# State-space stage: the first query tile goes ahead of the first turned input matrices, and one tile fewer follows the second half's chunk inputs

## The chip, the cores and the metric

The kernel runs on one core of a Trainium2 chip. The metric is the device time of one execution in microseconds (us). The core has five engines that run side by side and meet only at semaphores: TensorE (PE, with its weight loads shown as PEld), VectorE (DVE), ScalarE (ACT), GpSimd (POOL) and SyncE (SP, which here only issues transfers). Sixteen DMA engines move data for all queues.

## The reference, cut to what matters

One layer of a hybrid backbone over 640 tokens (512 latent, 128 context), width 1024, float32. The normalised input is projected to retention, attention and state-space inputs and gates (`h @ p['w_in']`); three branches read these, and a mixture of experts follows. The state-space branch is this, in each direction:

```
bu = jnp.einsum('gpi,blgi->blgp', b_bar, u)
_, xs = lax.associative_scan(_linear_combine, (a_seq, bu), axis=1, reverse=reverse)
y = jnp.einsum('gop,blgp->blgo', c_c, xs).real
```

with 32 groups of 16 channels and 64 complex states each, and `b_bar`, `a_seq` made from the layer's parameters. All of it, and the projections, must be computed before the retention stage starts.

## The kernel before, in words

The program is written engine by engine, and each engine runs its instructions in program order. Stage 0, which the change touches, computes two things at once: the state-space branch, which needs all engines in a long chain, and 33 **projection tiles**, plain products on PE that fill PE's time while the chain is elsewhere. The stage ends in a barrier that all five engines join (`phase_end`); nothing of the retention stage is issued before it.

The tuple `ORDER` (lines 601 to 603) sets the order of stage 0. A name with 0 or 1 is a step of the chain for the first or second half of the groups; a bare number is so many projection tiles. PE, ACT and DVE each walk through the same `ORDER`: PE computes (`steps`, `tiles`), ACT takes results out of PE's banks, and DVE has only the chain's steps. The steps, in order:

- `begin`: normalisation, modulation, and the projection of the state-space input `u`.
- `F0`, `F1`: DVE multiplies the input matrices by powers of the state factor into the buffers `FP` (`cmul`, lines 1758 to 1763), for the forward and then the backward direction; PE turns them (line 649, sixteen transposes into two banks), and ACT copies the turned matrices out (line 1434). `FP` is used for both directions, so DVE begins the backward product only when ACT has copied the forward ones: `dve.wait_ge(f_done, 2 * hf + 1)`. Between the two products DVE does `backward_powers` (lines 1959 to 1964).
- `K`: DVE computes output powers (the same lines), PE the lag kernels (line 798), DVE collects them, and POOL copies them into place with eight transfers inside the chip's memory (line 2678, "toeplitz transfers" below).
- `U`: PE turns the chunked input (line 809).
- `V`: PE computes the chunk inputs (line 821). DVE takes them over only when the toeplitz transfers have landed (`dve.wait_ge(toe_in, ...)`), and then does the **state work**: scan and rotations in both directions, ending at line 2054. For the second half it also computes rotations, which POOL does for the first.
- `Y0`, `Y1`, `out`: PE's outputs (lines 834 and 843), which need the state work; `params` prepares the second half.

The projection tiles, numbered 0 to 32 in the order in which they are computed, are of three sizes. Tiles 0 to 7 are queries (line 690): four pairs of a wide tile, 128x512, and a narrow one, 128x128. Tiles 8 to 27 are 128x512 each (line 673, four weight blocks of five tiles: retention keys, values and gate, attention queries). Tiles 28 to 32 are 128x256 (attention keys and values, one weight block). Each tile is eight products (sixteen rows of the trace where nothing is missing, since each float32 product stands there twice). Tiles go to PE banks 6 and 7 in turn, and ACT empties them (lines 1469, 1477, and lines 1475 to 1480 with sums of squares for the attention tiles).

Weight blocks of the projection alternate between two slots. SP issues the load of a block when the last tile of the block two before it has been computed (line 1258). So the load for tiles 28 to 32 (1 MB) is issued when tile 22, the last of the retention gate, is done.

```
for step in ORDER:
    if isinstance(step, int):
        tiles(step)
    else:
        steps[step[0]](step[1])
```

Of the kernel before, what the change touches and what calls it, by code (L numbers as in the profile page):

```python
# [46 lines left out]
def build(nc, a, STOP=99):  # L47
# [72 lines left out]
    U = r.take(GH_, NC)  # L120
# [3 lines left out]
    V = r.take(2, 2, GPH, SC)  # L124
# [466 lines left out]
    for j, (which, q, last_tile) in enumerate(WEIGHTS):  # L591
# [6 lines left out]
    LOADED_BEFORE = [16 * len(range(j, len(WEIGHTS), RING)) for j in range(RING)]  # L598


    ORDER = (("begin", 0), ("F0", 0), 1, ("F1", 0), 2, ("K", 0), 2, ("U", 0), 2, ("V", 0), 5, ("Y0", 0), 1,
             ("Y1", 0), ("out", 0), ("params", 1), 5, ("F0", 1), 1, ("F1", 1), 2, ("K", 1), 1, ("U", 1), 1, ("V", 1), 9, ("Y0", 1), 1,
             ("Y1", 1), ("out", 1))
    ROT_STEPS = 4 + 6 * 6
    PROJ_TILES = 8 + 5 * NT
    assert sum(x for x in ORDER if isinstance(x, int)) == PROJ_TILES

# [17 lines left out]
    def _(pe):  # L625
# [227 lines left out]
        def turn_outputs_s5(hf):  # L853
            sca.all_emptied(pe)
            Y = S[0:NC, :].rearrange("c (t f) -> c t f", t=Q)
            for kb in range(2):
                for th in range(2):
                    out = sca.open(pe)
                    for j in range(4):
# [6 lines left out]
                     out=turn_outputs_s5)  # L866
        for step in ORDER:
            if isinstance(step, int):
# [503 lines left out]
    def _(act):  # L1372
# [88 lines left out]
        def tiles(count):  # L1461
            for _ in range(count):
# [15 lines left out]
                else:  # L1478
# [6 lines left out]
                     out=turn_outputs_s5)  # L1485
        for step in ORDER:
            if isinstance(step, int):
# [239 lines left out]
    def _(dve):  # L1727
# [329 lines left out]
        def final_states(hf):  # L2057
# [7 lines left out]
                     K=lag_kernels, U=turn_U, V=chunk_inputs, Y0=none, Y1=final_states, out=none)  # L2065
        for step in ORDER:
            if not isinstance(step, int):
# [900 lines left out]
```

## Time and profile before

| | |
|---|---|
| time, median of 3 runs | 1292.4 us (1289.39 to 1293.4) |
| the profiled execution: time / span of its instructions | 1289.23 us / 1287.5 us |
| PE busy | 1197.3 us (93%) |
| DVE busy | 547.4 us (43%) |
| ACT busy | 217.6 us (17%) |
| POOL busy | 221.2 us (17%) |
| mean granted TensorE clock | 0.970 of full speed |

The span runs from the first instruction to the last. Busy time is a sum over stages with different limits, so what an edit in stage 0 is worth has to be read from stage 0, which ends about 357 us into the span. The granted clock has two levels here, full (2.4 GHz) and half (1.2 GHz); a mean between them is a mix.

### The profile page before, as it was taken

The numbers are of one execution on the slowest core, as the hardware profiler recorded it, in microseconds if no ns is written. First come the engines' busy times: TensorE is split into PE (matmuls) and PEld (weight loads), VectorE is DVE, ScalarE is ACT, GpSimd is POOL, SyncE is SP. The second block draws the span as 40 slices with busy tenths as digits, with TensorE's granted clock in tenths as the row PEclk, the third lists the DMA queues.
The fourth block names the chain that finished last, engine by engine and source line by source line (L and its number), as shares of the span: only waits on it lengthen the run. The fifth ranks groups of instructions, "written<-read, shape, count | busy, mean of one in ns | idle before, by whom it ended". The sixth has DMA issues, their size and how long they took to land. (4 is left out here: it accounts for less than half of the span.)

```text
span 1287.5 us, 15066 instructions
## 1 busy us (share of the span) xinstructions
PE 1197.3 (93%) x5900; PEld 585.5 (45%) x5900; DVE 547.4 (43%) x1255; ACT 217.6 (17%) x533; POOL 221.2 (17%) x329
## 2 busy tenths in 40 slices
PE   3989999999988999999999999999879998999993
PEld 2446564464856544444444444445543343343331
DVE  5585728749445313323312322434781321121246
ACT  3121021103352222222210000101101000001001
POOL 3029100010089330000000123320120000000030
PEclk9899998999999999999999999999799998999997
DMA  9432410140310181101203467662189999999982
GB/s 322 165 127 22 88 66 21 66 66 1 131 52 21 66 306 53 66 3 63 66 0 132 163 215 273 206 251 84 46 306 362 401 372 370 388 372 388 399 305 85
DMA packets 94158, 221.73 MB, mean 172 GB/s; under 512 B 7464, under 2 KB 9272, under 8 KB 93568
## 3 DMA queue, kind: packets, MB, share of 16 engines
q1 hardware_dynamic: 78000, 173.37, 37.5%
q0 software_dynamic: 14128, 41.01, 10.6%
q10 hardware_dynamic: 1952, 6.31, 1.2%
q8 instruction: 49, 0.80, 0.3%
q14 instruction: 29, 0.24, 0.1%
HBM read 190.19 MB, written 28.38 MB: 170 GB/s over the span
## 5 line engine op out<-in xcount | busy, mean ns | idle before, releaser
L886 PE MATMUL banks<-wring,HT 128*128 128x512 f32 x480 | 216.6, 599 | 0.0
L1126 PE MATMUL banks<-REG 128*32 128x512 f32 x1008 | 177.3, 596 | 0.0
L673 PE MATMUL banks<-wring,HT 128*128 128x512 f32 (+1 forms) x400 | 159.7, 559 | 0.5 <-ACT REG L1442 0.5
L1019 PE MATMUL banks<-wring,REG 128*128 128x512 f32 x320 | 139.4, 594 | 1.5 <-DVEq L433 1.5
L886 PEld LDWEIGHTS banks<-wring,HT 128*128 128x128 f32 x480 | 88.1, 191 | 95.7 <-issue 93.3
L673 PEld LDWEIGHTS banks<-wring,HT 128*128 128x128 f32 x400 | 76.3, 193 | 78.4 <-issue 75.3
L1019 PEld LDWEIGHTS banks<-wring,REG 128*128 128x128 f32 x320 | 60.1, 190 | 78.2 <-issue 76.1
L1126 PE MATMUL banks<-wring,REG 128*32 128x512 f32 x432 | 80.8, 624 | 3.6 <-DMA REG<-w_gate 3.6
L1126 PEld LDWEIGHTS banks<-REG 128*32 128x32 f32 x1008 | 47.3, 110 | 67.1 <-issue 67.1
L1041 PE MATMUL banks<-wring,REG 128*128 128x512 f32 x160 | 69.7, 593 | 0.0
L2138 DVE TENSOR_REDUCE REG<-banks 128x1 f32<-128x640 f32 (+1 forms) x40 | 26.8, 712 | 72.5 <-PE banks L960 72.5
L649 PE MATMUL banks<-ident,REG 128*128 128x128 f32 x250 | 38.3, 308 | 20.5 <-ACT REG L1412 7.7
L1126 PE MATMUL banks<-HT,REG 128*32 128x512 f32 x288 | 56.5, 593 | 0.0
L2144 DVE COPY REG<-banks 128x640 f32<-128x640 f32 (+1 forms) x40 | 26.9, 713 | 54.3 <-PE banks L970 54.3
L649 PEld LDWEIGHTS banks<-ident,REG 128*128 128x128 f32 x250 | 32.2, 159 | 32.7 <-ACT REG L1412 7.9
L2435 DVE SCALAR_TENSOR_TENSOR REG<-HT,banks 128x512 f32<-128x512 f32 x13 | 8.9, 688 | 88.5 <-ACT HT L1655 88.3
L1041 PEld LDWEIGHTS banks<-wring,REG 128*128 128x128 f32 x160 | 30.0, 190 | 35.4 <-issue 35.4
L1512 ACT ACTIVATE REG<-banks 128x512 f32<-128x512 f32 x30 | 17.8, 595 | 158.8 <-PE banks L886 158.8
L1122 PE MATMUL banks<-REG 128*128 128x512 f32 x96 | 42.6, 597 | 1.4 <-ACT REG L1662 1.4
L2462 DVE TENSOR_TENSOR REG<-banks,REG 128x512 f32<-128x512 f32 x24 | 16.6, 692 | 58.0 <-PE banks L1126 32.7
L752 PE MATMUL banks<-wring,HT 128*128 128x512 f32 x80 | 39.6, 653 | 1.4 <-DVE HT L1906 1.4
L1126 PEld LDWEIGHTS banks<-wring,REG 128*32 128x32 f32 x432 | 21.2, 115 | 38.1 <-issue 38.1
(406 smaller groups left out, 1516.6 us busy)
## 6 DMA issues: line engine op xcount, KB each, us to landing
wring<-w_in SPq DMA_DIRECT2D x11, 2048.0 KB, 7.7
REG<-w_down SPq DMA_DIRECT2D x10, 2048.0 KB, 18.1
REG<-w_gate SPq DMA_DIRECT2D x9, 2048.0 KB, 24.1
HT<-w_ada SPq DMA_DIRECT2D x8, 2048.0 KB, 8.6
REG<-w_up SPq DMA_DIRECT2D x8, 2048.0 KB, 20.6
wring<-w_up SPq DMA_DIRECT2D x7, 2048.0 KB, 16.7
scratch_x<-REG POOLq DMA_DIRECT2D x17, 512.0 KB, 10.4
wring<-w_gate SPq DMA_DIRECT2D x4, 2048.0 KB, 17.7
```

The source lines that it names most:

```text
L649: last = nc.tensor.transpose(out[:, P * j:P * j + P], src, ident[:])
L673: last = mm(out[:, 0:cols], HT[:, k, P * t:P * t + P], w[:, k, 0:cols], start=k == 0, stop=k == KD - 1)
L752: last = mm(outs[t], HT[:, k, P * t:P * t + P], w[:, k, :], start=k == 0, stop=k == KD - 1)
L886: last = mm(chan.bank(), HT[:, k, P * (i % NT):P * (i % NT) + P], gate[1][:, k, :], start=k == 0, stop=k == KD - 1)
L1019: last = mm(out, x[:, k, P * t:P * t + P], w[:, k, :], start=k == 0, stop=k == 3)
L1041: last = mm(out, MERT[:, k, P * t:P * t + P], out_w[n][1][:, k, :], start=k == 0, stop=k == KD - 1)
L1122: last = mm(out, columns(k), ws[0][:, k, cols], start=k == 0, stop=k == ks - 1)
L1126: last = mm(out[js, :], columns(k)[:, js], ws[j == 3][:, k, cols], start=k == 0, stop=k == ks - 1)
L1512: chan.give(A(TG[GATE_ORDER[i // NT]][:, i % NT, :], src, ACT.Tanh, scale=0.5))
L2138: V_.tensor_reduce(AMAX[:, half:half + 1], flat[:, 1024 * half:1024 * half + P * n], AX.X, ALU.max, negate=True).then_inc(s_max[half], 1)
L2144: cp(PT[half][:, 0:n, P * b:P * b + P], flat[:, 1024 * half:1024 * half + P * n].rearrange("p (c q) -> p c q", c=n)).then_inc(pt_ready[hal ...
L2462: done(tt(OUT[:, n % 2, ns], banks[:, 5 + half, :], GAIN[:, ns], ALU.mult))
```

## The change

One number 1 is put between `begin` and `F0` of the first half, and the 9 after `V` of the second half becomes 8. The tiles keep their own order, so tile 0 moves ahead of `F0`, and every later tile up to number 23 moves one gap earlier. No instruction is added or removed.

```
-    ORDER = (("begin", 0), ("F0", 0), 1, ("F1", 0), 2, ("K", 0), 2, ("U", 0), 2, ("V", 0), 5, ("Y0", 0), 1,
-             ("Y1", 0), ("out", 0), ("params", 1), 5, ("F0", 1), 1, ("F1", 1), 2, ("K", 1), 1, ("U", 1), 1, ("V", 1), 9, ("Y0", 1), 1,
+    ORDER = (("begin", 0), 1, ("F0", 0), 1, ("F1", 0), 2, ("K", 0), 2, ("U", 0), 2, ("V", 0), 5, ("Y0", 0), 1,
+             ("Y1", 0), ("out", 0), ("params", 1), 5, ("F0", 1), 1, ("F1", 1), 2, ("K", 1), 1, ("U", 1), 1, ("V", 1), 8, ("Y0", 1), 1,
              ("Y1", 1), ("out", 1))
```

On PE, from the end of `begin` to `K` of the first half (752: projection of `u`; 649: turned input matrices, sixteen transposes each for `F0` and `F1`; 690: query tiles; 798: lag kernels), `-` being before and `+` after:

```order
 L752 MATMUL banks<-wring,HT 128x512 x24
-L649 MATMUL banks<-ident,REG 128x128 x16
 L690 MATMUL banks<-HT,wring 128x512 x8
 L649 MATMUL banks<-ident,REG 128x128 x16
 L690 MATMUL banks<-HT,wring 128x128 x8
+L649 MATMUL banks<-ident,REG 128x128 x16
 L690 MATMUL banks<-HT,wring 128x512 x8
+L690 MATMUL banks<-HT,wring 128x128 x8
 L798 MATMUL banks<-REG 16x128 x64
```

The wide tile 0 now stands before `F0`; between `F0` and `F1` stands the narrow tile 1 where the wide tile 0 was; and between `F1` and `K` a wide and a narrow tile, where there were a narrow and a wide one.

On ACT, at the same place (1426: copies of the projected `u`; 1434: copies of turned input matrices; 1469: copies of query tiles):

```order
 L1426 ACTIVATE REG<-banks 128x512 x5
-L1434 ACTIVATE REG<-banks 128x512 x4
 L1469 ACTIVATE REG<-banks 128x512
 L1434 ACTIVATE REG<-banks 128x512 x4
 L1469 ACTIVATE REG<-banks 128x128
+L1434 ACTIVATE REG<-banks 128x512 x4
 L1469 ACTIVATE REG<-banks 128x512
```

The copies of `F0`, on which DVE's backward product waits, now come after the copy of tile 0.

On PE around `V` of the second half (821: chunk inputs; 673: projection tiles; 834: the first outputs, which need the state work):

```order
 L673 MATMUL banks<-wring,HT 128x512 x8
 L821 MATMUL banks<-REG 64x80 x64
-L673 MATMUL banks<-wring,HT 128x512 x40
+L673 MATMUL banks<-wring,HT 128x512 x32
 L673 MATMUL banks<-wring,HT 128x256 x32
 L834 MATMUL banks<-REG 80x128 x2
```

Eight tiles, four of them wide, stand between the chunk inputs and the outputs, where there were nine with five wide ones. The row ahead of 821 reads alike in both, but it was tile 22 and is now tile 23; tile 22 has moved into the gap between `K` and `U`. The instructions of DVE, POOL and SP keep their order.

## Rows read from the trace of the kernel before

**Rows 1.** Spans and granted clock of the core.

```profile
core 0: 1287.5 us, clock 0.970
```

**Rows 2.** PE in order of time, first half: start, duration, then idle before and its releaser.

```profile
81.75 1.04 PE L649 MATMUL banks<-ident,REG 128*128 128x128 f32 x8
...
84.30 7.03 PE L690 MATMUL banks<-HT,wring 128*128 128x512 f32 x16
94.26 3.64 PE L649 MATMUL banks<-ident,REG 128*128 128x128 f32 x16 [2.92 <-DVEq L1953]
...
138.98 2.05 PE L690 MATMUL banks<-HT,wring 128*128 128x128 f32 x16
140.87 27.63 PE L673 MATMUL banks<-wring,HT 128*128 128x512 f32 x64
168.82 0.64 PE L834 MATMUL banks<-REG 128*80 128x128 f32 x4 [0.32 <-issue]
```

**Rows 3.** DVE in order of time, first half.

```profile
85.36 1.36 DVE L1964 SCALAR_TENSOR_TENSOR REG<-REG 128x1152 f32<-128x1152 f32 x1
86.87 1.22 DVE L1758 TENSOR_TENSOR REG<-REG 128x1024 f32<-128x1024 f32 x1
...
92.92 1.22 DVE L1763 TENSOR_TENSOR REG<-REG 128x1024 f32<-128x1024 f32 x1
98.61 1.36 DVE L1959 TENSOR_TENSOR REG<-REG 128x1152 f32<-128x1152 f32 x1 [4.46 <-ACTq L1436]
...
105.77 1.49 DVE L1964 SCALAR_TENSOR_TENSOR REG<-REG 128x1152 f32<-128x1152 f32 x1
...
168.49 0.16 DVE L2054 TENSOR_TENSOR REG<-REG 128x8 f32<-128x8 f32 x1
```

**Rows 4.** ACT in order of time: last copies of F0 and of F1, first half.

```profile
84.02 1.08 ACT L1434 ACTIVATE REG<-banks 128x512 f32<-128x512 f32 x2 [0.26 <-PE banks L649]
...
97.21 1.32 ACT L1434 ACTIVATE REG<-banks 128x512 f32<-128x512 f32 x2 [0.35 <-PE banks L649]
```

**Rows 5.** Stretches of 2 us: five engines' busy times, granted clock, DMA share, GB/s.

```profile
94.00:96.00 2.00, 1.74 (x8) 1.57 (x8) 0.14 (x1) 0.59 (x1) 1.69 (x8) 0.55 0.11 29
96.00:98.00 2.00, 2.00 (x13) 1.80 (x12) 0.00 (x0) 1.27 (x4) 1.63 (x7) 0.59 0.02 4
```

**Rows 6.** PE in order of time, second half.

```profile
242.50 1.09 PE L649 MATMUL banks<-ident,REG 128*128 128x128 f32 x8 [1.46 <-DVEq L1953]
...
258.65 7.16 PE L798 MATMUL banks<-REG 64*16 64x128 f32 x128
...
282.11 4.81 PE L821 MATMUL banks<-REG 128*64 128x80 f32 x128
286.86 48.68 PE L673 MATMUL banks<-wring,HT 128*128 128x512 f32 x144
335.38 0.60 PE L834 MATMUL banks<-REG 128*80 128x128 f32 x4
```

**Rows 7.** DVE in order of time, second half.

```profile
282.56 0.09 DVE L2000 MEMSET REG<- 128x32 f32 x1 [12.85 <-DMA REG<-REG]
...
334.59 0.16 DVE L2054 TENSOR_TENSOR REG<-REG 128x8 f32<-128x8 f32 x1
```

**Rows 8.** POOL and SP in order of time: issues of transfers.

```profile
89.96 0.77 POOL L2672 DMA_DIRECT2D REG<-scratch_su  x1 [6.54 <-DMA scratch_su<-REG]
...
268.67 5.06 POOL L2678 DMA_DIRECT2D REG<-REG  x8 [73.30 <-DVE REG L1990]
...
282.21 0.37 SPq L1258 DMA_DIRECT2D wring<-w_in  x1
```

**Rows 9.** Stretches of 2 us, columns as in Rows 5.

```profile
276.00:278.00 2.00, 2.00 (x6) 0.95 (x5) 0.00 (x0) 0.00 (x0) 0.00 (x0) 1.00 0.95 94
...
284.00:286.00 2.00, 2.00 (x59) 1.95 (x57) 1.86 (x9) 0.00 (x0) 0.00 (x0) 1.00 1.06 365
```

**Rows 10.** PE in order of time, the first work behind the barrier.

```profile
357.49 3.82 PE L649 MATMUL banks<-ident,REG 128*128 128x128 f32 x20 [2.02 <-POOLq L433]
```

## The prediction

> **What bounds the kernel now.** I read the page first: PE is busy for 93% of the span. A change that leaves PE's work as it is can therefore only change how long PE waits and at which clock it runs. So I listed PE in order of time through stage 0, then DVE and ACT at each of PE's waits, to see what each wait is for and how much cover there is where PE doesn't wait.
>
> In the first half PE comes from the projection of `u` to `F0` at 81.75 without a wait, and to tile 0 at 84.30. It then waits 2.92 us for `F1`, because DVE's backward product ends at 92.92 + 1.22 = 94.14 [rows 2, 3]. That product began at 86.87, right behind the backward powers (85.36 + 1.36 = 86.72); the ACT copies of `F0`, which it also needs, had ended at 84.02 + 1.08 = 85.10 [rows 3, 4]. So here DVE binds, with 1.8 us in hand on the ACT side. In the second half PE waits 1.46 us at `F1` and nowhere for longer. At 335.38 it reaches the outputs, and DVE's state work had ended at 334.59 + 0.16 = 334.75 [rows 6, 7]. The nine tiles behind `V` (48.68 us) cover the state work with only 0.6 us to spare.
>
> **The change, part by part.** All tiles are computed as before, so PE's work cancels and the sum is one of waits and of clock.
>
> *Tile 0 ahead of F0.* PE wasn't waiting at 81.75, so the tile hides nothing there, and delays `F0`. Four wide tiles take 27.63 us, 6.9 each [rows 2]. The `F0` copies end at 85.10 + 6.9 = 92.0. The next handshake of this kind took 0.08 us (copies end 97.21 + 1.32 = 98.53, DVE starts at 98.61) [rows 3, 4], so the backward product starts at about 92.1 and not 86.87, takes its 94.14 - 86.87 = 7.27 us, and ends at 99.4; PE's `F1` starts 0.12 us later, at 99.5. Meanwhile PE has done `F0` (84.30 + 6.9 = 91.2) and the narrow tile 1 (2.05 us, row at 138.98), and is idle from 93.2 to 99.5: 6.3 us in place of 2.92. Cost: **+3.3**. The ACT copy of tile 0 stands ahead of the `F0` copies as that of the last `u` tile does now, so it adds nothing.
>
> The product also moves into time in which POOL computes rotations. The last of DVE's power steps took 1.36 us at 85.36 and 1.49 beside POOL's later work at 105.77 [rows 3], a tenth more. For 7.27 us that would be at most 0.7; I take **+0.5**, bounds 0 and 0.7. The Trainium skill (SBUF — State Buffer, "SBUF: two separate sides") says that VectorE and GpSimd take a shared port for a whole instruction and the loser blocks fully. By that, each of the six instructions could wait for one POOL instruction of a similar length, and the term would, as an estimate, be up to 7 us; the tenth in the row speaks against so much.
>
> *Between here and V of the second half* nothing changes but the clock on the wall. `F1` runs as before, `K` follows it at the same distance, and the gaps hold the same sizes: a wide and a narrow tile swap places. Behind `V` of the first half stand five wide tiles (34.5 us) in place of one narrow and four wide (about 29.5): PE reaches `Y0` some 10 us later than its 168.82, with the state work (168.65 now, about 5 later) long done, and the 0.32 us before it may go: **-0.3**. From there each step of the chain is 10 us later and each wait is as it was, since the second half's `params` start from `Y1` of the first.
>
> *One tile fewer behind V of the second half.* `K` on PE doesn't wait (258.65) [rows 6], so the lag kernels, the toeplitz transfers and the state work keep their distance to PE. With 6.9 us less of cover PE reaches the outputs at 328.5 on the old clock, and the state work ends at 334.75: a wait of **+6.3** where there was none. What is late next is everything: `Y0`, `Y1`, `out`, the final states, and the barrier, behind which PE starts at 357.49 when POOL has joined [rows 10]. So a later end of the stage moves the rest of the kernel.
>
> *A load that meets the toeplitz transfers.* Tile 22 now ends before `U`, not before `V`. The 1 MB load that SP issued at 282.21, when the toeplitz transfers had landed (282.56 on DVE) [rows 7, 8], is issued when the first tile behind `K` ends, at 258.65 + 7.16 + 6.9 = 272.7 [rows 6]: in the middle of those transfers, which POOL issues from 268.67 on [rows 8]. They take the DMA engines' whole time (share 0.95), and the load alone moves at 365 GB/s with share 1.06, so it needs 1.05 MB / 365 GB/s = 2.9 us of the same engines [rows 9]. DVE waits for the transfers, and the state work starts when they land. The nearest row for such a meeting is POOL's wait of 6.54 us at 89.96 for a small store that was under way beside a 2 MB load of SP [rows 8]. Bounds: 0, if the load fits between the small packets, and 4.5, if the transfers fare like that store. I take the whole of the load, **+2.9**. It adds to the wait at `Y0`, whatever it does to PE inside `V`.
>
> *The clock.* After its 2.92 us of idle PE ran `F1` at 0.55 and 0.59 of full clock from 94 to 98 [rows 5], the half level (1.2 GHz); after 1.46 us, at 242.50, the second half's `F1` starts with no such loss [rows 6]. The longer wait at `F1` costs no second fall, since there was one already. The new wait at `Y0`, 6 us or more, should bring one. Behind the old wait the half level lasted from 94.26 to about 97.6 (a mean of 0.59 up to 98 leaves 0.4 us at full), 3.4 us, in which PE does half the work: **+1.7**. Bounds: 0, and 3.3 if the fall lasts through the whole first output group (6.5 us).
>
> Sum: 3.3 + 0.5 - 0.3 + 6.3 + 2.9 + 1.7 = **14.4 us**. The profiled execution took 1289.2 us, 3.2 less than the median of the runs shown, so it becomes 1303.6 and the median 1306.8. I forecast **1306**.
>
> **The rivals.** About 0.3% (3.9 us) is what a measurement can tell from no change.
>
> - *The load doesn't disturb.* Its packets slip in between the small ones, and both waits come without that term: 14.4 - 2.9 = 11.5, some 1304. For it: 94 GB/s shows engines that are held by small packets, not by bytes [rows 9]. Against: the store at 89.96. A chance of 0.25; the full sum has 0.52.
> - *Part of a wait is taken back.* Either wait could shrink by a few us, for instance if the clock stays up and the port costs nothing, or if DVE's work goes quicker where POOL now leaves it alone: 4 to 8 us, 1296 to 1300. A chance of 0.10.
> - *The second wait doesn't come.* The state work would have to end 6 us earlier against PE, because the toeplitz transfers, for which DVE waits 12.85 us [rows 7], land sooner. Then 3.5 us are left, from the first half alone: 1296 on the median, within 0.3%. Nothing in the rows that surrounds those transfers goes away; a load is added. A chance of 0.08.
> - *Faster, by the clock.* The mean granted clock is 0.970 [rows 1], so 0.03 x 1287.5 / 0.5 = 77 us of the span run at half, which costs about 39 us. All later work moves by some 14 us, and if falls of the clock then vanish elsewhere, time comes back. It decides from the point where 29 us of half clock vanish, since each gives back half. The Trainium skill (TensorE: Matmul & The Clock Gate, "What's actually happening") says that the window in which the chip counts activity runs free of the program. Against it: the fall that I know follows an idle stretch that stays, and falls would have to vanish and none be added. A chance of 0.03.
> - *Much slower.* Bounds of port, load and clock together: 14.4 + 0.2 + 1.6 + 1.6 = 18 us, 1310. A chance of 0.02 for more than the range.
>
> **How the numbers follow.** The likeliest case, 0.52, gives 1304 to 1309 with its own bounds and the spread of the runs (4 us). The case without the disturbed transfers reaches down to 1301. Both hold 0.77; with the upper half of the third case the range **1299 to 1311** holds a little over 0.8. Faster 0.03; within 0.3% 0.09, which is the case without the second wait and 0.01 from the foot of the third; slower 0.88.
>
> **What would show it.** In the new profile: tile 0 (line 690, 128x512) right behind line 752; DVE's backward product released by ACT, near 92; PE idle for about 6.3 us ahead of `F1`; `Y0` of the first half without a wait near 179; the toeplitz wait of the second half (line 2000) near 15.7 us in place of 12.85; PE idle for 6 us or more ahead of line 834 in the second half, less by what it stands inside `V`; a clock of 0.5 to 0.6 behind that wait; and the barrier some 14 us later, with the stages behind it as long as they were. The prediction is wrong if PE doesn't wait at the second half's `Y0`, or if a stage behind the barrier gets shorter.

## The result and the profile after

The changed kernel took 1303.9 us (median of 4 runs, 1303.2 to 1305.5), the kernel before 1291.7 us beside it: a ratio of 1.0096, 95% interval [1.0079, 1.0112]. Taken once more for a second trace, it was 1302.7 us (6 runs) against 1291.1, ratio 1.0095 [1.0078, 1.0113]. So it is slower by 12 us. The profiled executions, 1305.5 both times, lie high among their runs, and that of before low; their stage 0 is 13.9 and 15.5 us longer than that of before.

PE in order of time, first half (start, duration, then idle before and its releaser), answers to [rows 2]:

```profile
80.78 7.03 PE L690 MATMUL banks<-HT,wring 128*128 128x512 f32 x16
...
89.97 1.95 PE L690 MATMUL banks<-HT,wring 128*128 128x128 f32 x16
98.28 3.77 PE L649 MATMUL banks<-ident,REG 128*128 128x128 f32 x16 [6.36 <-DVEq L1953]
...
112.27 7.16 PE L798 MATMUL banks<-REG 64*16 64x128 f32 x128 [1.04 <-DVEq L1975]
...
178.25 0.60 PE L834 MATMUL banks<-REG 128*80 128x128 f32 x4
```

Tile 0 stands at 80.78, right behind line 752, and PE is idle for 6.36 us where it was idle for 2.92. At `Y0` (178.25) the 0.32 us of idle are gone. DVE at the same place, answers to [rows 3]:

```profile
90.84 1.22 DVE L1758 TENSOR_TENSOR REG<-REG 128x1024 f32<-128x1024 f32 x1 [5.09 <-ACTq L1436]
...
96.94 1.23 DVE L1763 TENSOR_TENSOR REG<-REG 128x1024 f32<-128x1024 f32 x1
102.76 1.48 DVE L1959 TENSOR_TENSOR REG<-REG 128x1152 f32<-128x1152 f32 x1 [4.59 <-ACTq L1436]
...
110.50 1.67 DVE L1964 SCALAR_TENSOR_TENSOR REG<-REG 128x1152 f32<-128x1152 f32 x1
```

The backward product, which began right behind the powers before, now stands idle for 5.09 us until ACT has copied `F0`. It then takes 98.17 - 90.84 = 7.33 us, as before (7.27). The power steps behind it take 112.17 - 102.76 = 9.41 us in place of 107.26 - 98.61 = 8.65 [rows 3].

PE in order of time, second half, answers to [rows 6, 10]:

```profile
241.00 1.04 PE L649 MATMUL banks<-ident,REG 128*128 128x128 f32 x8
...
252.27 1.15 PE L649 MATMUL banks<-ident,REG 128*128 128x128 f32 x8 [1.92 <-DVEq L1953]
...
269.81 7.16 PE L798 MATMUL banks<-REG 64*16 64x128 f32 x128
...
297.38 2.51 PE L821 MATMUL banks<-REG 128*64 128x80 f32 x64 [1.67 <-DVE REG L2013]
...
347.92 1.11 PE L834 MATMUL banks<-REG 128*80 128x128 f32 x4 [6.29 <-issue]
...
356.33 3.72 PE L673 MATMUL banks<-wring,HT 128*128 128x256 f32 x16
...
372.00 3.95 PE L649 MATMUL banks<-ident,REG 128*128 128x128 f32 x20 [2.02 <-POOLq L433]
```

Two waits are new: 1.67 us inside `V`, where DVE has not yet emptied a bank that PE writes next, and 6.29 us at `Y0`. What DVE waits for, and since when it could have been there, stands in the time order of DVE, POOL and SP, answers to [rows 7, 8]:

```profile
295.52 0.09 DVE L2000 MEMSET REG<- 128x32 f32 x1 [14.66 <-DMA REG<-REG]
...
347.60 0.17 DVE L2054 TENSOR_TENSOR REG<-REG 128x8 f32<-128x8 f32 x1
...
279.83 5.06 POOL L2678 DMA_DIRECT2D REG<-REG  x8 [74.06 <-DVE REG L1990]
...
284.07 0.37 SPq L1258 DMA_DIRECT2D wring<-w_in  x1
```

The 1 MB load is issued 4.2 us behind the first toeplitz transfer. From that issue to DVE's start are 295.52 - 279.83 = 15.69 us; before it was 282.56 - 268.67 = 13.89. The state work ends at 347.77, and PE starts `Y0` 0.15 us later. The clock, in stretches of 2 us (busy times of five engines, granted clock, DMA share, GB/s):

```profile
98.00:100.00 2.00, 1.72 (x8) 1.57 (x8) 0.17 (x1) 0.57 (x1) 1.69 (x7) 0.50 0.01 4
...
254.00:256.00 2.00, 2.00 (x9) 1.72 (x8) 0.00 (x0) 1.03 (x3) 0.00 (x0) 0.50 0.00 0
...
350.00:352.00 2.00, 2.00 (x16) 1.39 (x12) 0.00 (x0) 0.00 (x0) 0.00 (x0) 0.50 0.03 8
```

The half level (0.50) is there behind the first half's `F1`, behind the second half's `Y0`, and also behind the 1.92 us at the second half's `F1`, where before there was none. One more stretch at half stands in both kernels, behind `out` of the first half: in the windows of 2 us from 192 to 202 before and from 202 to 210 after.

**One ruler for all traces.** Runs start at slightly different times, so places are compared by their distance to the first instruction behind line 752 (81.75 before, 80.78 after, 82.12 in the second trace of after). From each distance that of before is taken off, and the work that after has done more by then: the narrow tile (1.95 us) at `K` of the first half, a wide one (6.9) up to `V` of the second.

| PE starts | before | after | second trace | lost, net of the tile | forecast up to here |
|---|---|---|---|---|---|
| `K`, first half | 25.65 | 31.49 | 31.44 | 3.9, 3.8 | 3.3 + 0.5 = 3.8 |
| `Y0`, first half | 87.07 | 97.47 | 97.41 | 3.5, 3.4 | 3.5 |
| `F1`, second half | 160.75 | 171.49 | 170.35 | 3.8, 2.7 | 3.5 |
| `K`, second half | 176.90 | 189.03 | 187.69 | 5.2, 3.9 | 3.5 |
| `Y0`, second half | 253.63 | 267.14 | 265.85 | 13.5, 12.2 | 12.7 |
| behind the barrier | 275.74 | 291.22 | 289.68 | 15.5, 13.9 | 14.4 |

(The 25.65 is from `before_again`, below.) Behind the barrier the span goes on for 930.0 us before (928.8 in `before_again`) and 931.7 and 931.9 after. The changed order has 928.7 there in `load_late`, below, so these 2 to 3 us aren't shown to come from the change.

### The profile page after: what moved, and what is told of

It reads as the page before. It is cut to its first block and busy times, and to the rows that moved or that the text cites. A ratio compares the mean times of both kernels' runs of the same rounds, so it can differ in the third digit from the quotient of the medians.

```text
span 1303.7 us, 15065 instructions
## 1 busy us (share of the span) xinstructions
PE 1204.8 (92%) x5900; PEld 590.9 (45%) x5900; DVE 544.4 (42%) x1255; ACT 217.7 (17%) x533; POOL 223.4 (17%) x329
```

## The experiments

**Is the pattern set by the order of the work?** `before_again` and `after_again` are the two kernels once more.

> The kernel before, once more, for a second trace of it. If the clock in the second half is a matter of chance from one execution to the next, F1 of the second half may start at half clock here, with 1.4 to 1.8 us lost; if it is set by the order of the work, the stretch from F1 to K takes 16.2 us as in the first trace. The time is that of before, ratio 1.000 within 0.2%.

> The changed kernel once more, for a second trace. If its pattern is set by the order of the work: waits of 6.2 to 6.5 us at F1(0) and Y0(1) and near 1.9 us at F1(1), half clock behind each, F1(1) to K(1) 17.5 us, first instruction behind the modulation to the barrier 291 us within 1, and a median of 1302 to 1305. If the fall of the clock at F1(1) was chance: F1(1) to K(1) near 16.2 us and 1.4 us less.

`before_again`: ratio 1.000 [0.9988, 1.0012]. PE in order of time:

```profile
81.81 1.04 PE L649 MATMUL banks<-ident,REG 128*128 128x128 f32 x8
...
107.46 0.72 PE L798 MATMUL banks<-REG 64*16 64x128 f32 x10 [0.82 <-DVEq L1975]
...
242.38 1.09 PE L649 MATMUL banks<-ident,REG 128*128 128x128 f32 x8 [1.24 <-DVEq L1953]
...
258.54 1.71 PE L798 MATMUL banks<-REG 64*16 64x128 f32 x28
```

`after_again`, PE in order of time:

```profile
99.67 3.77 PE L649 MATMUL banks<-ident,REG 128*128 128x128 f32 x16 [6.42 <-DVEq L1953]
...
240.81 1.04 PE L649 MATMUL banks<-ident,REG 128*128 128x128 f32 x8
...
252.47 3.65 PE L649 MATMUL banks<-ident,REG 128*128 128x128 f32 x16 [2.30 <-DVEq L1953]
...
269.81 7.16 PE L798 MATMUL banks<-REG 64*16 64x128 f32 x128
...
347.97 1.11 PE L834 MATMUL banks<-REG 128*80 128x128 f32 x4 [6.26 <-issue]
```

The waits at `F1` and `Y0` come back within 0.4 us (that of 1.04 us at the first half's `K` doesn't: it is 0.20). `F1` to `K` of the second half is 16.15 and 16.16 us in the two traces of before, 17.54 and 17.34 in those of after, and 17.52 and 17.66 in `load_late` and `wait_filled`, below, which have the changed order too: the fall of the clock at the second half's `F1` belongs to that order and not to one run.

The barrier's distance, 289.68, missed the expected 291 by a little more than 1 us, and for that the stretch at half clock behind the first half's `out` accounts. By the clock of the 2 us windows it lasts 6.8 us before, 6.8 after, and 3.4 in `after_again`. From `Y0` of the first half (178.25 and 179.53) to `F0` of the second (241.00 and 240.81) PE takes 62.75 us after and 61.28 in `after_again`; before it took 62.87 both times. So this fall isn't set by the order alone.

**The two halves of the change.** `front_only` has tile 0 ahead of `F0` and takes the tile from behind `V` of the first half; `last_only` takes one from behind the second `V` and puts it behind the first. So each also changes the cover at the first half's `Y0`, which the change itself does only net.

```
front_only
-    ORDER = (("begin", 0), ("F0", 0), ... ("V", 0), 5, ...
+    ORDER = (("begin", 0), 1, ("F0", 0), ... ("V", 0), 4, ...
last_only
-    ... ("V", 0), 5, ... ("V", 1), 9, ...
+    ... ("V", 0), 6, ... ("V", 1), 8, ...
```

> The tile ahead of F0 alone: it is taken from the gap behind V of the first half (4 in place of 5), and from there on every gap holds what it held before. Two waits theory: PE's wait ahead of F1 of the first half grows from 2.9 to about 6.3 us; PE then reaches Y0 of the first half with 6.9 us less cover, about 2 us before the state work ends there, and waits for it; the second half has no new wait and its toeplitz wait stays near 12.9 us. Together about +5 us on the kernel before, some 1296 to 1297. Rival, that all of the loss is made behind V of the second half: F1's longer wait is given back at Y0, and the time is that of before, 1291 to 1293.

> One tile fewer behind V of the second half alone: the tile is added behind V of the first half (6 in place of 5), and nothing stands ahead of F0. Two waits theory: F1 of the first half waits 2.9 us as before; PE waits about 6 us ahead of Y0 of the second half, its first output group runs some 2 us longer at half clock, and the load that meets the toeplitz transfers adds 2 us; together about +10 us on the kernel before, some 1301 to 1302. Rival, that the state work has slack once the front is as it was: no wait at Y0 and the time of before.

`front_only`: 1300.1 us, ratio 1.0068 [1.0053, 1.0082]. PE in order of time:

```profile
101.22 3.77 PE L649 MATMUL banks<-ident,REG 128*128 128x128 f32 x16 [6.37 <-DVEq L1953]
...
176.29 0.64 PE L834 MATMUL banks<-REG 128*80 128x128 f32 x4 [2.09 <-issue]
...
249.54 3.77 PE L649 MATMUL banks<-ident,REG 128*128 128x128 f32 x16 [4.27 <-DVEq L1953]
...
267.46 7.16 PE L798 MATMUL banks<-REG 64*16 64x128 f32 x128
```

`last_only`: 1301.6 us, ratio 1.0072 [1.0058, 1.0086]. PE in order of time:

```profile
293.94 2.51 PE L821 MATMUL banks<-REG 128*64 128x80 f32 x64 [1.79 <-DVE REG L2013]
...
344.42 1.11 PE L834 MATMUL banks<-REG 128*80 128x128 f32 x4 [6.21 <-issue]
```

Each half brings its own wait in full, 6.37 at `F1` and 6.21 at `Y0`, and costs some 9 us alone; on the ruler (starts at 83.72 and 82.57, ends of the barrier at 366.60 and 368.07) the barrier is 7.1 and 9.8 us later. The halves add up to more than the whole. On the ruler that comes from `front_only`: it lacks the wide tile behind `V` of the first half, so it waits 2.09 us at `Y0` there, which its forecast of about +5 had. At the second half's `F1` it then waits 4.27 us, with half clock behind it: 267.46 - 249.54 = 17.92 us to `K` in place of 16.15. These 1.8 us are most of that forecast's miss on the ruler (7.1 us in place of 5); the median, 8.6 us above before, missed it by more, and what adds the rest isn't settled. (The wait of 4.27 is no further loss: PE came early, with no stretch at half clock behind `out`, and `F1` starts 73.25 us behind `Y0` in place of 73.68.) `last_only` met its forecast of 1301 to 1302.

**The load that meets the toeplitz transfers.** `load_late` is the changed kernel with SP's load held back until the transfers have landed.

```
+            if n == SU_BLOCK + 6:
+                sp.wait_ge(toe_in, 16 * Q * 2)
```

> The changed kernel, with one more wait on SP: the 1 MB load for tiles 28 to 32 is issued only when the toeplitz transfers of the second half have landed. If the meeting costs what the traces say (15.7 us from the first issue to DVE's start in place of 13.9), that stretch goes back to about 13.9, PE's stop inside V of the second half (1.7 us) goes, the wait at Y0 stays near 6.3, and the time falls by about 1.8 us, to some 1302. Rival, that the transfers were later for another reason: the stretch stays at 15.7 and the time at 1304.

It took 1301.8 us, ratio 1.0081 [1.0066, 1.0096], 1 to 2 us below the changed kernel, which the intervals don't separate; the trace does. POOL, SP, DVE and PE in order of time:

```profile
279.79 5.06 POOL L2680 DMA_DIRECT2D REG<-REG  x8 [74.03 <-DVE REG L1992]
293.75 0.37 SPq L1260 DMA_DIRECT2D wring<-w_in  x1
293.88 0.09 DVE L2002 MEMSET REG<- 128x32 f32 x1 [13.06 <-DMA REG<-REG]
...
293.24 5.01 PE L821 MATMUL banks<-REG 128*64 128x80 f32 x128
...
346.22 1.11 PE L834 MATMUL banks<-REG 128*80 128x128 f32 x4 [6.22 <-issue]
...
355.44 3.72 PE L673 MATMUL banks<-wring,HT 128*128 128x256 f32 x16
```

Without the load the transfers take 293.88 - 279.79 = 14.09 us, and `V` doesn't stop; the wait at `Y0` stays, since PE comes there earlier too. With the load they take 15.69 us after, and 15.77 and 15.83 in `after_again` and `last_only`; in `front_only`, where the load comes behind them, 14.18. So up to `Y0` the load's price is the stop inside `V`, 1.7 us (346.22 - 80.80 = 265.42 on the ruler in place of 267.14). At the barrier only 0.9 of it is left (290.30 in place of 291.22), because the first output group took 355.44 - 346.22 = 9.22 us here and 8.41 in the changed kernel: half clock lasted longer behind the wait.

**The clock behind the waits.** `wait_filled` is the changed kernel with fourteen products, whose results nobody reads, in the wait at the second `Y0`; `before_filled` is the kernel before with three and two such products ahead of its two `F1`.

```
wait_filled
+                if step == ("Y0", 1):
+                    out = pro.open(pe)
+                    for k in range(14):
+                        mm(out[:, 0:256], HT[:, k % KD, 0:P], proj[1][:, k % KD, 0:256], start=k == 0, stop=k == 13)
before_filled
+                if step[0] == "F1":
+                    out = pro.open(pe)
+                    n = (3, 2)[step[1]]
+                    for k in range(n):
+                        mm(out, HT[:, k, 0:P], proj[1][:, k, :], start=k == 0, stop=k == n - 1)
```

> The changed kernel, with 14 more products (128x256, about 6 us, their result is overwritten by the next tile) on PE ahead of Y0 of the second half. If PE only waits there for the state work, the products are free, the idle stretch shrinks from 6.3 to under 1 us, the clock stays up, the first output group takes 6.5 us in place of 8.4, and the time falls by about 2 us, to some 1302. Rival, that PE's own work sets the time there: the time rises by the 6 us of the products, to 1310.

> The kernel before, with products whose result is overwritten on PE ahead of F1: three of 128x512 in the first half (2.6 us of the 2.9 that PE waits there), two in the second (1.7 us). If the half clock behind the waits costs time, F1 of the first half takes 2.3 us in place of 3.6, K starts 1 us earlier, and the time falls by 1 to 3 us, to 1289 or 1290; in the second half the products cost up to 0.3 us where PE waits 1.5 and nothing where it waits longer. Rival, that the clock there is of no account because VectorE sets the pace: the time of before.

`wait_filled`, PE in order of time:

```profile
343.79 6.21 PE L874 MATMUL banks<-wring,HT 128*128 128x256 f32 x28
350.17 0.64 PE L834 MATMUL banks<-REG 128*80 128x128 f32 x4 [0.17 <-issue]
...
356.65 3.72 PE L673 MATMUL banks<-wring,HT 128*128 128x256 f32 x16
```

The first output group takes 356.65 - 350.17 = 6.48 us at full clock; in the changed kernel it took 356.33 - 347.92 = 8.41, in its second trace 8.17. So the fall behind the wait costs 1.7 to 1.9 us in these two, and 2.7 in `load_late` (9.22). The rival's 1310 didn't come, so the products fitted into the wait; the median, 1303.1 us, ratio 1.0086 [1.0070, 1.0102], can't show so little.

`before_filled`, PE in order of time:

```profile
94.30 1.09 PE L649 MATMUL banks<-ident,REG 128*128 128x128 f32 x8 [0.35 <-DVEq L1958]
...
106.02 4.21 PE L798 MATMUL banks<-REG 64*16 64x128 f32 x74 [0.57 <-DVEq L1980]
...
136.75 2.50 PE L821 MATMUL banks<-REG 128*64 128x80 f32 x64 [1.26 <-DVE REG L2018]
```

The first half's `F1` ran at full clock, and PE came to `K` 1.42 us earlier than in `before_again` (by the ruler, with 81.79 as its start), but lost it inside `V`. It was expected to be 1 to 3 us faster, and took 1296.0 us, ratio 1.0041 [1.0026, 1.0056]. Its barrier is 0.3 us later than before; the rest of the loss lies behind the barrier (938.8 us in the profiled execution in place of 930.0), where nothing was changed. That stays unexplained, and so this run gives no price of the clock in the whole time.

**An order that does better.** Four kernels use what the change gets wrong. `narrow_front` computes each query pair narrow tile first, so that the tile ahead of `F0` is the short one; its counts are 1 ahead of `F0`, 4 behind the first `V` and 9 behind the second.

```
-                    h, context = i // 2, i % 2
+                    h, context = i // 2, 1 - i % 2
```

> A narrow tile (128x128, 2 us) ahead of F0 in place of the wide one: each pair of query tiles is computed narrow first, one tile stands ahead of F0, and the gap behind V of the first half holds 4 wide tiles in place of a narrow one and 4 wide; the second half is as before. Gate theory (a tile ahead of F0 costs what it has over the 1.8 us that ACT's copies have in hand): the backward product starts about 0.2 us later than before, PE waits some 1.2 us ahead of F1 in place of 2.9 and keeps its full clock, and about 2 us at Y0 of the first half; together -1 to +1 us, 1290 to 1292. Rival, that any tile ahead of F0 delays the chain by its length or breaks the order: F1's wait doesn't shrink and the time rises by 3 us or more.

It took 1293.5 us, ratio 1.0017 [1.0008, 1.0026], 1.5 us above its forecast. PE, and POOL at its toeplitz transfers, in order of time:

```profile
94.28 1.09 PE L649 MATMUL banks<-ident,REG 128*128 128x128 f32 x8 [1.42 <-DVEq L1953]
...
169.16 0.85 PE L834 MATMUL banks<-REG 128*80 128x128 f32 x4 [2.16 <-issue]
...
120.88 4.49 POOL L2678 DMA_DIRECT2D REG<-REG  x8 [0.29 <-POOL REG L2655]
```

The wait at `F1` is halved and the clock stays up there, yet nothing is won: POOL issues the toeplitz transfers only behind its rotations, however early the lag kernels are, and with one tile fewer behind `V` the wait moves to `Y0`, with half clock behind it. At the second half's `F1` it waits 2.37 us, again with half clock behind it (17.47 us to `K` in place of 16.15). So in `narrow_copies_first` POOL issues the first half's transfers ahead of the last step of its rotations. `before_copies_first` does that alone.

```
+        def toeplitz_copies(hf):
+            pool.wait_ge(kp_ready, hf + 1)
+            for s in range(Q):
+                pool.dma_start(TOE[16 * s:16 * s + 16, :, :], ...).then_inc(toe_in, 16)
...
             for m in (1, 2, 4, 8, 16, 32):
+                if m == 32:
+                    toeplitz_copies(0)
```

> narrow_front with one edit more: GpSimd issues the first half's eight toeplitz transfers ahead of the last step of its rotations instead of behind it. In narrow_front the lag kernels were ready at 118.8 (L1990 116.35 to 117.5, and the wait of the transfers on the last rotation was 0.29 us to 120.88), so the earlier lag kernels were not passed on. If that theory is right, the transfers are issued near 117.6, 3 us earlier, the V(0) stop of 1.37 us and the Y0(0) wait of 2.16 us are gone or nearly gone, and with the wait the half clock behind it (1.6 us): 3 to 5 us less than narrow_front's 1293.5, 1289 to 1290.5, at or a little below the kernel before. The rival, that the transfers take as long as their descriptors and the other queues allow whenever they are issued, or that the rotation's last step, now beside them and the copies, is late for V: 1293 or more.

> The kernel before with GpSimd's first-half toeplitz transfers ahead of its last rotation step, alone. In it the lag kernels are ready about 1 us ahead of the rotations' end, and TensorE waits only 0.32 us at Y0(0): 0 to -0.5 us against the kernel before, no change that can be told. If the rotation's last step becomes late for the first half's state, slower by its delay of about 5 us; it has some 20 us to spare.

They took 1290.2 us each: ratios 0.9997 [0.9985, 1.0008] and 0.9998 [0.9987, 1.0010]. The first is some 3 us better than `narrow_front`; neither can be told from before. Its POOL, DVE and PE in order of time:

```profile
116.46 4.68 POOL L2636 DMA_DIRECT2D REG<-REG  x8 [3.77 <-DVE REG L1990]
...
134.28 0.56 DVE L2012 COPY REG<-banks 128x384 f32<-128x384 f32 x1 [3.02 <-PE banks L821]
...
167.52 0.63 PE L834 MATMUL banks<-REG 128*80 128x128 f32 x4 [2.10 <-issue]
```

The transfers are early now, and DVE stands 3.02 us for PE's `V`, which has become the late one. `narrow_inputs_first` lets `V` pass one narrow tile.

```
-    ... ("U", 0), 2, ("V", 0), 4, ...
+    ... ("U", 0), 1, ("V", 0), 5, ...
-                    h, context = i // 2, 1 - i % 2
+                    h, context = i // 2, i % 2 if i >= 6 else 1 - i % 2
```

> narrow_copies_first with the first half's chunk inputs V(0) one small tile earlier on TensorE (one tile between U(0) and V(0), five behind it, and the last query pair wide first, so that the tile that passes V is the narrow one of 1.95 us). In narrow_copies_first VectorE stood 3.02 us at the first copy of V, waiting for TensorE, with the toeplitz matrices there, and TensorE waited 2.10 us at Y0(0). If V's place on TensorE is what is late, V starts 2 us earlier, Y0(0) waits 0.1 to 0.5 us, no half clock follows it (1.6 us), and the time is 2 to 3.5 us below narrow_copies_first's 1290.2: 1287 to 1288.5, ratio to the kernel before 0.997 to 0.998. The rival, that the start of the second half is set by another chain (VectorE's from the parameters on), so that what is won at Y0(0) comes back as a longer wait at F1(1): 1289.5 to 1290.5.

It took 1288.1 us (12 runs) against 1291.2 (17 runs): ratio 0.9977 [0.9967, 0.9987], faster than both kernels. PE in order of time (the first instruction behind line 752 is at 83.48):

```profile
167.37 0.64 PE L834 MATMUL banks<-REG 128*80 128x128 f32 x4 [0.31 <-issue]
...
240.44 3.57 PE L649 MATMUL banks<-ident,REG 128*128 128x128 f32 x16 [2.45 <-DVEq L1953]
...
356.64 3.89 PE L649 MATMUL banks<-ident,REG 128*128 128x128 f32 x20 [2.03 <-POOLq L433]
```

`Y0` is 83.89 behind the start of the ruler in place of 87.07, and the barrier 273.16 in place of 275.74. The rival, that the gain at `Y0` comes back at the second half's `F1`, is true in part: that wait is 2.45 us in place of 1.46 and brings half clock. `F1` comes 3.8 us earlier than before, and `K` behind it (257.68 - 83.48 = 174.20 in place of 176.90) only 2.7.

## Why the prediction was right

The forecast was 1306 us in a range from 1299 to 1311, and 1303.9 was measured, slower as forecast. Step by step, with the table above:

- **Tile 0 ahead of F0, +3.3: right.** ACT's `F0` copies released DVE, which then stood for 5.09 us: the tile's 6.9 less the 1.8 in hand. PE was idle for 6.36 us where 6.3 were forecast. `front_only` shows the same wait without the other half of the change.
- **The port, +0.5: the size right, the place wrong.** The backward product beside POOL's rotations took 7.33 us, no more than before. The power steps behind it took 0.76 us more (in the second trace 9.29, 0.64 more). Why there and not in the product wasn't tried, and no run moves POOL's rotations away, so that the port is the cause isn't shown.
- **The wait at the first half's Y0, -0.3: right**, and with it the argument that five wide tiles cover the state work: the loss falls from 3.9 to 3.5 us there.
- **The second wait, +6.3: right.** 6.29 and 6.26 us, and 6.21 in `last_only`.
- **The load that meets the toeplitz transfers, +2.9: mis-sized.** The load was issued where forecast and does disturb, so the first rival falls; but the transfers land 15.69 - 14.09 = 1.6 us later, by the runs with and without it, and not by the whole time of the load. It shows as a stop of 1.67 us inside `V`, which the prediction had left open, and not at `Y0`. (For its upper bound of 4.5 us, from the store's wait of 6.54, the prediction gives no working.)
- **The clock behind the wait at Y0, +1.7: right**, 1.9 and 1.7 by the first output group against `wait_filled`, and 2.7 in `load_late`, all within its bounds.
- **"Between here and V of the second half nothing changes": wrong by 1.2 to 1.4 us.** The wait at the second half's `F1` went from 1.46 and 1.24 to 1.92 and 2.30, and the clock fell behind it. What sets the wait there is DVE, and it grew by two things that go back to the half clock behind the first half's `out`. In the first trace `F1` starts 74.02 us behind the first half's `Y0` in place of 73.68, so DVE is later by 0.3 us: it stood 2.28 us for PE's line 704, already at half clock, in place of 2.02. In the second trace `F1` starts after 72.94, and PE, with the shorter stretch at half, reaches `F0` 1.6 us earlier against `Y0` than before. Why the clock falls there sooner or for a shorter time in one run than in another isn't settled.

So the mis-sized load (-1.2) and the fall of the clock at the second half's `F1` (+1.2 to 1.4) cancelled, and that is luck: the traces lose 13.9 and 15.5 us up to the barrier against a sum of 14.4. The medians differ by less, 11.6 to 12.2 us, which is why 1306 was 2 us too high. By the medians alone the rival that the load doesn't disturb (some 1304) was nearer; only the traces and `load_late` rule it out. Single runs of before lie between 1286.8 and 1294.1 us, so one pair of traces tells the whole time no closer than that; which part of the 2 us is chance of the profiled runs is not settled.

## What to carry to other kernels

Filler work ahead of a step that nobody waits for there isn't free: it delays the whole chain behind that step by what it is longer than the time in hand there (here 6.9 us against 1.8; the narrow tile of 1.95 us delayed `F1` by nothing that can be seen). So if something must stand there, it should be the shortest piece. A piece that is taken from behind the last step before a barrier is paid in full as soon as the cover there is used up; here the cover had 0.6 us to spare of 48.7. And when one link of a chain is made earlier, look for what stands next to it in its queue: here the gain came only when lag kernels, transfers and chunk inputs had all been moved, one after the other (moving the chunk inputs alone wasn't run).

## What the runs showed of the hardware that was not expected

- The length of an idle stretch doesn't decide alone whether PE's clock falls. It fell after 1.92 us (the changed kernel's second `F1`) and after 2.16 (`narrow_front`, `Y0`), and not after 2.09 and 2.10 us (`front_only` and `narrow_copies_first`, `Y0`), where the first products took 0.63 and 0.64 us, as without a wait. At one place the same program also differs between two runs: behind the first half's `out` PE stood at half clock for 6.8 us in the changed kernel's first trace and for 3.4 in its second.
- A load of 2.9 us of the DMA engines' time that meets transfers holding them at a share of 0.95 [rows 9] delayed these by 1.6 us and not by 2.9. Its bytes came late: issued at 284.07, it had not raised the rate from 288 to 290, 96 GB/s at a share of 0.98. In the stretch in which both ran the engines moved 269 GB/s, against 94 of the transfers alone:

```profile
292.00:294.00 2.00, 2.00 (x24) 1.00 (x24) 0.00 (x0) 0.58 (x4) 0.00 (x0) 1.00 0.98 269
```
